# Opening one token tile at a time: the second and third tile of x loaded, transposed and normalised inside the first feed-forward

## The diff under test

SyncE waits, ahead of the second tile of x, until the third `w_mod` block (block 2) has landed. Only tile 0 is transposed and normalised before the feed-forward. Tile 1 is transposed after (b, jj, t) = (0, 1, 0) and its squares are summed after (1, 0, 0); tile 2 is transposed after (1, 1, 0) and its squares are summed after (0, 0, 1). On ScalarE the copies, squares, the root and the application of a tile all stand at its X_AFTER point, and on VectorE the copies and the scaling do. In the input projection of b = 0 and 1 the order of tiles is as it was.

```diff
+        X_AFTER = {(0, 1, 0): 1, (1, 1, 0): 2}
+        SUMS_AFTER = {(1, 0, 0): 1, (0, 0, 1): 2}
@@ TensorE, ffn
                     if (jj, t) == (1, 2) and mod_after_in(i, b):
                         mod_block(mod_after_in(i, b))
+                    if i == 0 and (b, jj, t) in X_AFTER:
+                        x_tile(X_AFTER[b, jj, t])
+                    if i == 0 and (b, jj, t) in SUMS_AFTER:
+                        norm_sums(0, SUMS_AFTER[b, jj, t], sq8)
@@ TensorE, opening
             x_tile(0)
-            x_tile(1)
-            norm_sums(0, 0, sq8)
             e.wait_ge(*at("scT"))
             mod_block(0)
-            x_tile(2)
-            norm_sums(0, 1, sq8)
-            mod_block(1)
-            norm_sums(0, 2, sq8)
-            mod_block(2)
-            mod_block(3)
+            norm_sums(0, 0, sq8)
+            for hb in range(1, 4):
+                mod_block(hb)
             ffn(0)
@@ ScalarE, ffn
-                e.wait_ge(*at("hT", i, 2, 7))
+                e.wait_ge(*at("hT", i, 0 if i == 0 else 2, 7))
...
                     e.activation(tmp[n % 3], banks.of("g", i, b, jj, t), AF.Silu).then_inc(*inc("sgt", i, b, jj, t))
+                    if i == 0 and (b, jj, t) in X_AFTER:
+                        tt = X_AFTER[b, jj, t]
+                        x_tile(tt)
+                        norm_squares(0, tt, sq8)
+                        norm_rstd(0, tt)
+                        norm_apply(0, tt)
@@ ScalarE, opening
             norm_squares(0, 0, sq8)
-            x_tile(1)
             norm_rstd(0, 0)
-            norm_squares(0, 1, sq8)
-            x_tile(2)
-            norm_rstd(0, 1)
-            norm_squares(0, 2, sq8)
-            norm_rstd(0, 2)
...
-            for t in range(3):
-                norm_apply(0, t)
+            norm_apply(0, 0)
             ffn(0)
@@ VectorE, ffn
+                    if i == 0 and (b, jj, t) in X_AFTER:
+                        x_tile(X_AFTER[b, jj, t])
+                        norm_scale(0, X_AFTER[b, jj, t])
@@ VectorE, opening
             x_tile(0)
-            x_tile(1)
             mod_add(0)
-            x_tile(2)
...
             norm_scale(0, 0)
-            norm_scale(0, 1)
-            norm_scale(0, 2)
@@ SyncE
             for c in range(NCH):
+                if c == 4:
+                    e.wait_ge(*slots.landed(("mod", 2)))
                 e.dma_start(out=xst[c], in_=xin[c * 128:(c + 1) * 128, :]).then_inc(*dma("x%d" % (c // 4), c))
```

## The program it belongs to

```
mod = silu(c) @ w_mod + b_mod                       # nine vectors of 1024: sh1, sc1, g1, sh2, ...
h = rmsnorm(x, norm_ffn1) * (1 + sc1) + sh1
g, u = split(h @ ffn1_w_in)                          # 1024 -> 2 * 2816
x = x + 0.5 * g1 * ((silu(g) * u) @ ffn1_w_out)      # 2816 -> 1024
h = rmsnorm(x, norm_mix) * (1 + sc2) + sh2
x = x + g2 * mixer(h)                                # gated linear attention and SSD heads
h = rmsnorm(x, norm_ffn2) * (1 + sc3) + sh3
x = x + 0.5 * g3 * swiglu(h, ffn2_w_in, ffn2_w_out)
y = rmsnorm(x, final_norm)
```

## Where the time went without the edit

| what | value |
|---|---|
| time, median of 3 runs | 1632.48 us (1631.94 to 1634.25) |
| the profiled execution's own time | 1634.05 us |
| its span, slowest core | 1632.5 us (cores 1619.4 to 1632.5) |
| TensorE busy | 1404.7 us, 86% |
| VectorE, ScalarE, GpSimd busy | 672.1, 647.8, 205.4 us |
| share of the chain that ended last | PE 69%, DVE 10%, issue 7%, ACT 6%, DMA 5% |
| PE busy from 0 to 60, 60 to 100 and 100 to 400 us | 33.65, 30.63 and 290.67 us |

### One profiled run, no edit

One profiled execution on the slowest core, in us unless ns is written; L12 is line 12 of the kernel. 1 busy time (PEld: TensorE's weight loads), 2 busy tenths in 40 slices (PEclk: granted clock), 3 DMA queues, 4 the chain that ended last, 5 costly groups with the idle time before them and its releaser, 6 DMA issues.

```text
span 1632.5 us, 25424 instructions; the slowest of 8 cores (1619.4 to 1632.5 us)
## 1 busy us (share of the span) xinstructions
PE 1404.7 (86%) x8637; PEld 732.1 (45%) x8774; DVE 672.1 (41%) x1328; ACT 647.8 (40%) x1460; POOL 205.4 (13%) x202
## 2 busy tenths in 40 slices
PE   4689999999977878588888996798649999999996
PEld 4344444444434454444444455445424444444444
DVE  2411112111466464746665428715866222221124
ACT  2811111101656365526776146636646211111035
POOL 1110111110212221111111103004000000000000
PEclk9799999999989998889999999899969999999998
DMA  9939767785567951353333522010403343334503
GB/s 235 147 37 119 102 92 92 86 106 54 54 79 100 127 85 27 50 65 46 46 47 53 65 39 40 2 26 1 53 1 51 41 55 50 45 34 49 53 3 152
DMA packets 186692, 106.60 MB, mean 65 GB/s; under 512 B 77622, under 2 KB 183367, under 8 KB 186568
## 3 DMA queue, kind: packets, MB, share of 16 engines
q0 software_dynamic: 172320, 85.24, 42.8%
q1 hardware_dynamic: 14248, 19.73, 3.7%
HBM read 179.70 MB, written 10.49 MB: 116 GB/s over the span
## 4 chain that ended last, share of the span: by engine, by line
PE 69%; DVE 10%; issue 7%; ACT 6%; DMA 5%; SPq 1%; DVEq 0%; POOL 0%; ACTq 0%; POOLq 0%
PE PS L490 63%; DVE SB L1370 2%; DMA SB<-ffn_w_in 2%; DMA SB<-xin 2%; ACT SB L1024 2%; DVE SB L1381 2%; DVE SB L1409 1%; DMA SB<-w_mod 1%; PE PS L769 1%; PE PS L506 1%; PE PS L817 1%; DVE SB L1427 1%; ACT SB L890 1%; ACT SB L958 1%; SPq L1631 1%
## 5 line engine op out<-in xcount | busy, mean ns | idle before, releaser
L490 PE MATMUL PS<-SB 128*128 128x512 bf16 (+4 forms) x5832 | 1141.4, 352 | 57.6 <-DVE SB L1285 8.6
L490 PEld LDWEIGHTS PS<-SB 128*128 128x128 bf16 x5948 | 526.7, 99 | 647.4 <-issue 100.0
L1169 DVE TENSOR_TENSOR SB<-SB,PS 128x512 bf16<-128x512 f32 x132 | 90.5, 688 | 371.0 <-PE PS L490 362.5
L916 ACT ACTIVATE SB<-PS 128x512 f32<-128x512 f32 x132 | 78.5, 597 | 375.9 <-PE PS L490 375.9
L1162 DVE SCALAR_TENSOR_TENSOR SB<-PS,SB 128x512 f32<-128x512 f32 x96 | 71.7, 751 | 211.3 <-PE PS L490 211.3
L890 ACT ACTIVATE SB<-SB 128x512 bf16<-128x512 f32 x96 | 54.0, 621 | 170.0 <-DVE SB L1162 170.0
L1024 ACT ACTIVATE SB<-PS,SB 128x128 f32<-128x128 f32 x384 | 108.7, 375 | 31.0 <-DVE SB L1409 27.2
L1532 POOL DMA_DIRECT2D SB<-ffn_w_in x44 | 38.7, 885 | 466.4 <-PE PS L490 361.1
L1409 DVE TENSOR_TENSOR SB<-SB 128x512 bf16<-128x512 f32 x96 | 67.0, 708 | 21.8 <-ACT SB L1024 19.5
L1532 POOL DMA_DIRECT2D SB<-w_in x52 | 46.3, 898 | 197.0 <-PE PS L490 197.0
L1156 DVE TENSOR_TENSOR SB<-SB 128x512 f32<-128x512 f32 x96 | 61.0, 688 | 23.9 <-ACT SB L896 23.1
(11 more groups left out here) (147 smaller groups left out, 1180.9 us busy)
## 6 DMA issues: line engine op xcount, KB each, us to landing
SB<-ffn_w_in POOLq DMA_DIRECT2D x44, 512.0 KB, 9.6
SB<-w_mod POOLq DMA_DIRECT2D x18, 1024.0 KB, 16.3
SB<-ffn_w_out POOLq DMA_DIRECT2D x16, 704.0 KB, 8.2
SB<-w_in POOLq DMA_DIRECT2D x16, 512.0 KB, 8.7
SB<-w_in POOLq DMA_DIRECT2D x8, 1024.0 KB, 10.1
SB<-w_out POOLq DMA_DIRECT2D x8, 1024.0 KB, 9.9
SB<-xin SPq DMA_DIRECT2D x12, 512.0 KB, 20.1
SB<-w_in POOLq DMA_DIRECT2D x24, 256.0 KB, 6.6
```

The lines of the kernel that those rows point to most:

```text
L490: ins = e.matmul(out, lhsT, rhs, start=(i == 0), stop=(i == last))
L916: e.activation(tmp[n % 3], banks.of("g", i, b, jj, t), AF.Silu).then_inc(*inc("sgt", i, b, jj, t))
L1169: e.tensor_tensor(actT[:, 2 * b + jj, t * 512:(t + 1) * 512], tmp[n % 3], banks.of("u", i, b, jj, t), ALU.mult).then_inc(*inc("actT", i, b ...
```

## Measured

New time over old: 1.0125, so slower.

The kernel became slower. Its time is 1657.1 us (median of 5) against 1634.25 us before, and the ratio, from the executions that no disturbance touched, is 1.0125, 95% interval 1.0101 to 1.015: 20.4 us of 1634.25. (Some executions of an eight-core program run in a slower state that has nothing to do with the kernel; they are left out of every ratio here, so a median of all runs can lie above what the ratio gives.)

The account below looks back on a forecast made before the run. Loading was taken to bound the opening until 78 us, TensorE what follows. The terms 8.8 + 5.5 + 1.5 + 2 = 17.8 us, less about 2 for the clock, gave about +15.5: 1648 us; predicted 1647, range 1638 to 1654.

Parts of the forecast that it names:

- The opening is bound by loading, and weight block 1 lands at about 78 us again: Opening: DMA engines are full until the feed-forward's second weight block lands, at 78.0 us before and about 78 us again.
- The order of the loads does not matter: Opening: the same bytes load ahead of the second weight block, only in another order, so it lands at about 78 us.
- 8.8 us of TensorE's own work come out of the shadow of the loading: Behind 78 us: tile 2's transposes (5.4 us) and two sums of squares (1.7 us each), formerly hidden in the loading.
- Waits for ScalarE: Feed-forward: TensorE waits 5.5 us in tile 2's transposes, 1.5 for its squares, 2 when banks run out.
- The clock gives 2 us back: Release of weight block 0: about 2 us off the sum, for the clock's slow start contained in the old 107.5 us.
- its walk along the timeline: Feed-forward: from tile 2's transposes ending at 98.5 us, weight block 0 is released near 123 us instead of 107.5.
- Nothing gives the delay back behind it: After weight block 0's release: TensorE is the bound, so the delay of about 15.5 us stays, giving 1648 us.

## Review

### Why the prediction was wrong

The direction was right and the size was too small: 1647 us was forecast with a range of 1638 to 1654, against 1632.48 before, so 14.5 us or 0.9%; measured were 1657.1 us, outside the range, and by the ratio 1.25% (1.0101 to 1.015), about 20 us. That ratio on 1632.48 us gives 1652.9 us, which is inside the range, so of the 10 us between forecast and measured time about 4 belong to the scatter of the executions (four of the five lie between 1649.83 and 1659.46 us); the other 6 are what the account has to explain.

The main cause of the outcome is ScalarE's chain for the root of tiles 1 and 2, which now runs inside the feed-forward in front of the silus that free the PSUM banks in which TensorE puts its results. With only that root left out (Ln, Exp, two table loads each time, and the application's wait for the sum), and all else of the change kept, the kernel was 0.4% slower than before instead of 1.25%, and the slot of weight block 0 was released, so that the next load could start, at 112.65 us instead of 126.45 (106.75 before, medians of the cores). So 13.8 of the 19.7 us of delay are that chain, with the slow clock behind its waits. The transposes moved into the feed-forward come next: with them put back into the opening and x loaded at once, the release came at 122.3 us, 4.2 us earlier, of which 1.25 us are the loading at once (125.2 us with that alone). With the root left out and the transposes put back it came at 109.35.

Step by step, on the slowest core:

- **The opening is bound by loading, and weight block 1 lands at about 78 us again.** Right: 76.9 us (78.0 before), with DMA shares of 1.1 to 1.2 up to 80 us. The first tile's feed-forward started at 63.2 us in place of 66.7 and gained almost nothing, since TensorE then waited for the same block and went on at 77.4 us in place of 78.25.
- **The order of the loads does not matter.** Right for the change: without SyncE's wait before the second tile of x it took 1.0137 times the old time, the same within the intervals. In the kernel before, the same wait alone cost 0.7%; its trace shows the first modulation block and the first sum standing behind the transposes of tile 1, which waited 20.15 us for x. I had not thought of that at all.
- **8.8 us of TensorE's own work come out of the shadow of the loading.** A little too much: two sums of 1.74 us and 32 transposes, which take 3.66 us at the full clock (0.114 each), are 7.1 us. The 5.35 us that I had for the transposes came from a stretch with a mean granted clock of 0.68: 32 transposes cost 3.66 us at 1.00 and, at 4.51 us for 20, 7.2 us at 0.50. So this price held a slow clock too.
- **Waits for ScalarE.** I had 5.5 us in the transposes of tile 2, 1.5 for tile 2's squares and 2 when the banks run out, 9.0 us in all. Measured were 6.70, none and 2.83, together 9.5 us. The mechanism was right: a product is done at 80.8 us, but its silu comes at 93.24, behind a table load, Ln, Exp, eight pieces and a second table load (82.61 to 93.23 us), and the transposes of tile 2 need its bank from their fourth group on. Letting the silu pass ahead of the root, with all work kept, released the slot 7.2 us earlier. The total was right in part by luck, since the wait for the squares did not occur; so was the end of those transposes at 98.5 us, as forecast: TensorE went on sooner than I had it, and the slow clock used that up. The Trainium skill, page "PSUM — Partial Sum Buffer", section "Engine vs sequencer instructions", says that ScalarE's queue is strictly first in, first out; the trace agrees, with that product waiting 12.4 us beside a silu of 0.6 us.
- **The clock gives 2 us back.** This is the step that failed. I took 2 us off the sum for the slow clock at the start of the old feed-forward, and charged nothing for the clock that the new waits would cost. The term had the other sign. After the wait of 6.70 us the granted clock is 0.50, its lower level of 1.2 GHz, and 20 transposes take 4.51 us where they would take 2.29 (20 x 0.114). After the wait of 2.83 us the 40 products to the release take 10.49 us (115.54 to 126.03) where 40 x 0.2157 are 8.63. That is 2.2 + 1.9 = 4.1 us, against 1.7 us of the same kind in the old stretch (78.25 to 107.51 us is 29.26 us for 128 products of 0.2157, or 27.6): +2.4 where I had -2. The Trainium skill, page "TensorE: Matmul & The Clock Gate", section "What's actually happening", knows the same two levels, 1.2 and 2.4 GHz; the trace agrees with 0.50 and 1.00 in these stretches.
- **The old value came from one core.** Even the 2 us were not there on most cores. In the kernel before, cores 1, 3 and 6 took 29.3 us for those 128 products, but cores 0, 4, 5 and 7 took 27.8 us at a granted clock of 1.00, with a wait for block 1 of up to 3.66 us just before. I had read core 6, the slowest, which released the slot at 108.0 us, against a median of 106.75. In the change both waits cost clock on all eight cores: the 20 transposes take 3.79 to 4.51 us, the last 40 products 10.2 to 10.5.
- **The sum again with what was measured:** -0.85 (block 1 earlier) + 7.1 + 9.5 + 2.4 = 18.2 us, against 18.5 us seen on that core (107.5 to 126.0 us). The median of the cores moved by 19.7 us. The forecast's own sum was 17.8 - 2 = 15.8 us, written as 15.5; its walk along the timeline (98.5 + six pairs of 3.5 + a sum of 1.7 + waits of 1.5 and 2) comes to 124.7 us and not to the 123 that it names. Without the 2 us taken off, the sum gives 125.3 and agrees with that walk. From the 14.5 us forecast to the 20.4 measured: 1.3 us of its own sum that the forecast left out, 2.4 for the terms above, 0.4 unexplained on that core, 1.2 from one core to the median, and 0.7 by which the time grew more than the release.
- **Nothing gives the delay back behind it.** Right: from the release to the start of the mixer the median core takes 338.1 us before and 338.2 after, and from there to the end 1182.9 us in both. Single cores differ from 332 to 344 us up to the mixer in both, mostly by how long TensorE waits for weights there. The 25.4 us between the two profiled spans are 18.5 us of later release, 2.5 us up to the mixer and 4.3 us behind it on that one core, so they are not the price of the change; the ratio is.

Not shown is how the 13.8 us split between Ln and Exp, the four table loads and the wait for the sum, since they were left out together. On core 6 the reckoning above has 9.5 us of waits and 4.1 us of slow clock, 13.6 us; with the root left out 1.7 us of waits stayed there (1.46 + 0.23), and its release came 11.4 us earlier (126.56 to 115.13 us), close to the 11.9 that remain. Not shown either is why nearly equal waits lower the clock on one core and not on another.

### What to carry to other kernels

Work that stood in the shadow of a load was free here. Moved into a stage that TensorE bounds, it cost its own time, and the waits that it made on the engine that empties PSUM cost more than that: 9.5 us of waits and 4.1 us of slow clock against 7.1 us of moved work. So before side work is put into a product loop, look at what each engine's instruction order puts in front of the instruction that frees a bank. And give each new wait of TensorE a term for its clock, with a range: in the change the wait of 6.7 us cost 1.5 to 2.2 us more behind it on every core, waits of about 2.8 us in these kernels cost between nothing and 1.9 us, and the waits of 1.3 to 2.0 us for weight block 1 cost nothing. Read such a price on several cores: the slowest core of one execution can be the one with the slow stretch.

### What the runs showed of the hardware

- TensorE's wait of 6.70 us ended at a granted clock of 0.50, which had fallen from 1.00 some 1.5 us before the end of the wait, and cost 2.2 us more in what came after it. After the wait of 2.83 us the clock was still 1.00 for the first 0.5 us, fell then, and cost 1.9 us. With the root left out, waits of 1.46 and 0.23 us were followed by a clock of 1.00.
- The length of the wait did not settle it. In the kernel before, a wait of 2.78 us (core 1) was followed by 29.3 us for 128 products and one of 2.79 us (core 5) by 27.8; with the transposes back in the opening, four cores kept 1.00 after a wait of 2.82 or 2.83 us and four did not.
- A table load took 1.28 us, and the activation behind it began at once: the load at 91.95 us ends at 93.23, the silu starts at 93.24; the activation before it had ended at 91.93. The Trainium skill, page "ScalarE: Activation LUTs", section "What ACT_TABLE_LOAD costs", adds a drain of about 1.38 us to each switch, 2.66 us in all. No such gap shows here, and the measurement decides: 1.3 us a switch.
- Matmuls of 128x512 took 0.2157 us at a granted clock of 1.00 (in the kernel before a pair of 16 ends every 3.45 us from 92 to 106 us). Float32 transposes of 128x128 took 0.114 us each at 1.00 (32 in 3.66 us) and 0.2255 at 0.50 (20 in 4.51 us); with SyncE's wait put into the kernel before, 32 took 6.41 us at a mean of 0.56.
